# Forty-eight transposes that nobody reads, taken out of the router of each layer

### What is the reference?

```python
def hierarchical_moe(h, w_rg, b_rg, w_re, b_re, w_gate, w_up, w_down):
    B, S, D = h.shape                                   # 1, 512, 1024
    t = h.reshape(-1, D)
    lg = t @ w_rg + b_rg                                # 4 groups
    pg = jax.nn.softmax(lg, axis=-1)
    g_sel = jnp.argmax(lg, axis=-1)
    gate_g = jnp.take_along_axis(pg, g_sel[:, None], axis=1)
    le = (t @ w_re + b_re).reshape(-1, 4, 8)
    le_sel = jnp.take_along_axis(le, g_sel[:, None, None], axis=1)[:, 0]
    pe = jax.nn.softmax(le_sel, axis=-1)
    top_p, top_i = lax.top_k(pe, 2)
    wts = gate_g * top_p / jnp.sum(top_p, axis=-1, keepdims=True)
    eid = g_sel[:, None] * 8 + top_i
    comb = jnp.sum(jax.nn.one_hot(eid, 32) * wts[..., None], axis=1)
    y = jnp.zeros_like(t)
    for e in range(32):
        a = jax.nn.silu(t @ w_gate[e]) * (t @ w_up[e])
        y = y + comb[:, e:e + 1] * (a @ w_down[e])
    return y.reshape(B, S, D)

for i in range(2):                                      # the layers
    mix = (mla_mixer if i == 0 else multiscale_pool)(...)
    x = x + jnp.concatenate([mix, xa], axis=-1) @ w_o[i]
    x = x + hierarchical_moe(rmsnorm(x, g_ffn[i]), ...)
```

### What does the change do?

The function `busy` and its two calls in `router` are taken out; everything else stays. TensorE issues 48 instructions fewer in each layer and waits in their place.

```diff
-            def busy(n):
-
-                for _ in range(n):
-                    pe.transpose(bank(4)[:, 0:P], X[:, 0, 0:P], ident[:, :])
-
             def router(l):
 
-                busy(40)
                 pe.wait_ge(sem("assigned"), l + 1)
                 for t in range(NT + 1):
                     for s in range(min(t + 1, NT)):
                         ins = pe.matmul(banks[7][:, t * E:(t + 1) * E], (before if s == t else onesb)[:, :], AB[:, s, :],
                                         start=(s == 0), stop=(s == min(t, NT - 1)))
                 ins.then_inc(sem("ranks_full"), 1)
-                busy(8)
 
                 pe.wait_ge(sem("first_marks"), l + 1)
```

### Where does the old version spend its time?

How to read it: one execution, slowest core, us unless ns; L and a number is a source line. 1 busy time by engine, 2 the same in 40 slices (tenths; PEclk the granted TensorE clock), 3 DMA queues, 4 the chain that set the end, 5 groups by cost and what they waited for, 6 DMA issues and landing times. The chain is left out here.

```text
span 949.4 us, 12000 instructions
## 1 busy us (share of the span) xinstructions
PE 782.4 (82%) x4884; PEld 513.5 (54%) x4884; DVE 308.7 (33%) x599; ACT 242.9 (26%) x534; POOL 138.7 (15%) x166
## 2 busy tenths in 40 slices
PE   4998989899999997777770798899899997777850
PEld 3676445578765554443430687488655553444420
DVE  4146676913521111101017814513521111111106
ACT  4245666602211111101015404502211111111102
POOL 4010010400121111110005400200121110100000
PEclk9999999999999999999995799999999999999995
DMA  9800000075799999999987300185799999999926
GB/s 330 288 1 1 0 1 1 1 287 223 280 361 419 419 419 420 420 419 421 421 362 286 107 1 1 37 369 215 310 342 421 419 421 419 419 420 421 413 110 260
DMA packets 53049, 258.29 MB, mean 272 GB/s; under 512 B 13922, under 2 KB 14978, under 8 KB 27904
## 3 DMA queue, kind: packets, MB, share of 16 engines
q1 hardware_dynamic: 43808, 241.18, 62.5%
q0 software_dynamic: 9184, 16.31, 4.9%
HBM read 250.51 MB, written 23.20 MB: 288 GB/s over the span
## 5 line engine op out<-in xcount | busy, mean ns | idle before, releaser
L1644 PE MATMUL bank<-WE,T 128*64 128x256 f32 x1408 | 158.4, 380 | 25.1 <-DMA WE<-in_w_expert_up_dram 12.5
L1644 PEld LDWEIGHTS bank<-WE,T 128*64 128x64 f32 x1408 | 105.2, 137 | 84.2 <-issue 24.5
L1195 DVE TENSOR_TENSOR T<-bank,T 128x256 f32<-128x256 f32 x32 | 13.6, 424 | 246.3 <-ACT T L864 246.2
L1657 PE MATMUL bank<-WE,T 128*64 128x512 f32 x352 | 80.4, 598 | 15.5 <-ACT T L871 13.7
L578 POOL DMA_INDIRECT expert_rows<-T,SIDX x32 | 32.1, 1003 | 394.3 <-DVE T L1202 394.3
L1644 PE MATMUL bank<-WIN,T 128*64 128x256 f32 x640 | 72.4, 381 | 17.1 <-DMA WIN<-in_w_expert_gate_dram 9.0
L864 ACT ACTIVATE T<-bank 128x256 f32<-128x256 f32 x32 | 12.3, 384 | 249.6 <-PE bank L1644 249.6
L1644 PEld LDWEIGHTS bank<-WIN,T 128*64 128x64 f32 x640 | 47.5, 137 | 45.6 <-issue 16.4
L1202 DVE COPY T<-bank 128x512 f32<-128x512 f32 x32 | 22.1, 691 | 137.7 <-PE bank L1657 137.7
L1657 PEld LDWEIGHTS bank<-WE,T 128*64 128x64 f32 x352 | 25.0, 136 | 55.7 <-issue 38.2
L878 ACT ACTIVATE T<-bank 128x512 f32<-128x512 f32 x32 | 19.1, 597 | 134.0 <-PE bank L1657 134.0
(11 more groups left out here) (290 smaller groups left out, 1228.8 us busy)
## 6 DMA issues: line engine op xcount, KB each, us to landing
WE<-in_w_expert_gate_dram SPq DMA_DIRECT2D x44, 1024.0 KB, 23.9
WE<-in_w_expert_up_dram SPq DMA_DIRECT2D x44, 1024.0 KB, 22.8
WE<-in_w_expert_down_dram SPq DMA_DIRECT2D x44, 1024.0 KB, 23.1
WIN<-in_w_expert_gate_dram SPq DMA_DIRECT2D x20, 1024.0 KB, 24.4
WIN<-in_w_expert_up_dram SPq DMA_DIRECT2D x20, 1024.0 KB, 23.1
XN<-in_w_expert_down_dram SPq DMA_DIRECT2D x20, 1024.0 KB, 22.8
WE<-in_w_o_dram SPq DMA_DIRECT2D x4, 2048.0 KB, 24.2
xn_rows<-HT SPq DMA_DIRECT2D x8, 512.0 KB, 2.8
```

The lines of the kernel that those rows point to most:

```text
L1644: ins = pe.matmul(out_[half(e), :], XGT[:, b, k, half(e)], units[e][:, k * FE:(k + 1) * FE], start=(k == 0), stop=(k == KD - 1))
L1657: ins = pe.matmul(bank(6 + j)[half(e), :], AT[:, k, half(e)], units[e][:, k * D + j * 512:k * D + (j + 1) * 512], start=(k == 0), stop=(k ...
```

### How fast was the old version?

| what | value |
|---|---|
| time, median of 3 (lowest to highest) | 952.39 us (952.29 to 954.34) |
| the profiled execution, its time / its span | 951.11 us / 949.4 us |
| TensorE busy / VectorE / ScalarE / GpSimd, share of the span | 82% / 33% / 26% / 15% |
| TensorE, its granted clock over the whole run | 0.964 of full speed |
| L1584, the transposes that nobody reads | 96, median 273 ns each, between 249.2 and 677.1 us |
| layer 0, DMA share over 249 to 266 / 266 to 270 / 270 to 275 / 280 to 400 us | 1.01 / 0.70 / 0.87 / 1.01 to 1.02 |
| layer 1, DMA share over 679 to 684 / 684 to 689 / 689 to 694 / 699 to 850 us | 1.00 / 0.27 / 0.63 / 1.02 |
| layer 0, load for pair 3's gate issued, after gate of pair 0 | 269.90 us |
| TensorE busy, 280 to 310 / 400 to 500 us, share | 0.97 / 0.74 |

### Faster or slower?

New time over old: 1.0057, so slower.

The kernel became slower: 958.23 us (median of 20 executions, 953.95 to 959.57) against 952.0 us for the kernel before (median of 20, 950.24 to 954.34). The ratio is 1.0057 with a 95% interval of 1.0046 to 1.0069; 0.57% of 952 us is 5.4 us, the interval 4.4 to 6.6 us. The medians themselves lie 6.2 us apart; losses are given here by the ratio, whose interval covers that. The profiled execution took 956.8 us with a span of 955.1 us. One execution is left out of a ratio further down: of the ten with 24 transposes behind pair 3's down product one took 2118.07 us, the other nine 951.14 to 953.92 us.

A forecast was written before the change was run, and what follows sets the result against it. The prediction took a dependency chain from logits through VectorE's choice to pair 0's gate as the bound, not a busy engine; two layers losing about 2.3 us each, 4.6 us, gave 957.0 us, range 954.2 to 960.0.

The forecast's parts named there:

- The transposes hold nothing up: Before the ranks and gathering product: VectorE releases TensorE after 0.73 and 0.20 us idle, so removing the transposes frees nothing.
- The clock falls in the pause: Both layers' routers: TensorE idles 5.1 us from about 249.5 us in layer 0; clock halves just before the ranks.
- The clock returns 3.5 to 5.5 us into the product, a loss of 1.7 to 2.7 us per layer (2.3 with the ranks' part): Gathering product, 7.13 us at full clock: half clock for its first 3.5 to 5.5 us, ending 1.7 to 2.7 us later.
- The ranks at half clock add 0.1 to 0.2 us: Ranks, before the gathering product in each layer: slower at half clock, adding some 0.1 to 0.2 us.
- The delay is on the path to the end, through the load that waits for pair 0's gate product: Pair 3's load waits for pair 0's gate; DMA engines already starve there, share 0.27 over 684 to 689 us.
- Nothing gives it back: After the starved stretch, DMA engines stay full until the expert stage ends, so the delay of about 2.3 us per layer remains.
- The sum: Whole kernel: two layers of about 2.3 us each, 4.6 us slower in all, giving 957.0 us.
- The other way out: Router pause: clock stays up, or falls only at the ranks and returns at once; 952.4 us, chance 0.13 for within 0.2%.

### Why was the prediction right, and which term was too small?

The main cause of the measured loss is TensorE's clock. Without the 48 transposes TensorE pauses 5.1 us before the ranks (the small bf16 products that follow the choice of experts), the granted clock falls from 2.4 to 1.2 GHz, and the product behind them, which gathers the rows of pair 0, the first pair of experts, takes 10.09 us in layer 0 and 9.70 us in layer 1, instead of 7.13 us. Those 5.5 us arrive at the end about unchanged: the ratio of 1.0057 is 5.4 us (4.4 to 6.6).

- **The transposes hold nothing up.** Right. Removing them moved neither the ranks (254.65 to 254.66 us) nor the start of the gathering product (256.29 to 256.31 us); both wait for VectorE.
- **The clock falls in the pause.** Right, and somewhat early: I had it fall just before the ranks, from one pause in which it took 4.3 us. It fell 2.5 us into the pause in layer 0 and 1.7 us in layer 1. That has no price, since nothing runs there. The Trainium skill, in "TensorE: Matmul & The Clock Gate" under "What's actually happening", describes the gate as one whose default is the low clock and which activity releases. The traces agree in this: with 84 cheap bf16 products (4.86 us) in place of the 40 transposes and 18 in place of the 8, that other work kept the clock at 1.00 and the product at 7.13 to 7.14 us, and the time at that of the kernel before (ratio 1.0003).
- **The clock returns 3.5 to 5.5 us into the product, a loss of 1.7 to 2.7 us per layer (2.3 with the ranks' part).** This is the term that was mis-sized. It returned 6.0 us into the product in layer 0 and 5.2 us in layer 1, and the product lost 2.96 and 2.57 us. Layer 1 lies inside the bounds for the return and layer 0 outside. The one return read before the change, 5.1 us after steady work began, was nearer to the truth than the shorter ones which the bounds allowed for. The same section of the Trainium skill says that the point of return differs from one execution to the next, by about half a microsecond either way. Here the scatter was wider: over the profiled executions, one for each of several kernels, it came 3.6 to 6.0 us after TensorE had steady work again.
- **The ranks at half clock add 0.1 to 0.2 us.** Too much: the product starts 1.65 us after them, 1.64 before.
- **The delay is on the path to the end, through the load that waits for pair 0's gate product.** Right, and shown from both sides. With nothing taken out and 24 more transposes ahead of the gathering product, at full clock, pair 0's gate product came 2.14 us later in each layer and the kernel lost 4.1 us (2.8 to 5.5). The same 24 behind pair 3's down product held TensorE up by about 2.9 us in each layer, and the time rose by 0.4 us (-1.0 to 1.7). What differs is the state of the loads. Ahead of pair 0's gate all three ring slots for weights are taken and the DMA engines have nothing queued: in the 8 us from 267 us on they idled 1.8 us before and 4.7 us after the change. Behind pair 3 they have work queued (share 1.01 to 1.02 from 280 to 480 us), and TensorE waits for them later on.
- **Nothing gives it back.** Right as far as the intervals reach. With the transposes taken out in layer 1 alone the time rose by 2.1 us (0.7 to 3.5), for a delay of 2.18 us in that layer's profile.
- **The sum.** 4.6 us was predicted and 5.4 us measured; 957.0 us against a median of 958.23 us. The 0.8 us between the sums are mainly the mis-sized return of the clock (5.5 us of delay by the profile instead of 4.6).

The other way out, that the clock stays up because the pause is hardly longer than the 4.3 us seen, did not come about in any profile: with the 40 gone, the clock fell in every profiled pause of 5.1 us, five of five. But the 4.3 us are no limit in either direction. In the kernel before, the clock also fell around pauses of 2.0 and 2.2 us in the expert stage (at about 381.8 and 801.6 us), and in the long pause between the layers it held for 5.2 us with the change. So that the clock would fall in a pause of 5.1 us was likely, not certain.

What stays open is the worth of the 8 transposes behind the ranks. With the 40 ahead of the ranks alone kept, the clock stayed at 1.00 in layer 0 and fell in layer 1 of the profiled execution (product 8.83 us), while the time was 1.0001 of that of before (0.9984 to 1.0019). With the 8 alone kept, half of the loss remained (2.7 us, 1.1 to 4.2).

### What carries over to other kernels?

Before taking out work that nobody reads, look at the pause it leaves and at what runs behind it: here 40 transposes, 4.6 us of work that held nothing up, and 8 more behind the ranks kept 2.6 to 3.0 us off the next product in each layer. Ask then whether the delayed instruction releases a load for a queue that has run dry; the same 2 to 3 us cost their full length there and nothing measurable four pairs later. And work that keeps the clock up should end before the awaited result comes: extra work that delayed the start of the product by 2.14 us in each layer cost 4.1 us in all (2.8 to 5.5).

### What did the runs show of the hardware that was not expected?

- The pause before the clock fell had no fixed length. Counted from the end of TensorE's last long work, it fell 4.3 us after it in the kernel before (at 501 us), 2.5 and 1.7 us with the change, and just under 1 us (0.95) with the transposes taken out in layer 1 alone:

```profile
673.00:674.00 1.00, 0.61 (x6) 0.49 (x5) 0.59 (x3) 0.00 (x0) 0.00 (x0) 1.00 1.03 434
674.00:675.00 1.00, 0.00 (x0) 0.00 (x0) 0.83 (x6) 0.22 (x1) 0.00 (x0) 0.78 1.07 385
675.00:676.00 1.00, 0.00 (x0) 0.00 (x0) 0.90 (x4) 0.00 (x0) 0.00 (x0) 0.50 0.88 356
```

- It could also hold longer than any of these: between the layers of the kernel after, TensorE's last product ended at 499.43 us and the clock fell at about 504.6 us, 5.2 us later:

```profile
504.00:506.00 2.00, 0.00 (x0) 0.00 (x0) 0.00 (x0) 0.60 (x1) 0.00 (x0) 0.66 0.02 8
```

- And a pause of 2 us could be enough. In the kernel before, in layer 0's expert stage:

```profile
380.88 5.35 PE L1657 MATMUL bank<-XN,T 128*64 128x512 f32 x16 [2.02 <-issue]
```

```profile
380.00:382.00 2.00, 1.12 (x6) 0.64 (x8) 0.00 (x0) 0.00 (x0) 0.00 (x0) 0.94 1.00 418
382.00:384.00 2.00, 2.00 (x7) 0.66 (x5) 0.00 (x0) 0.00 (x0) 0.00 (x0) 0.50 1.01 422
384.00:386.00 2.00, 2.00 (x8) 0.60 (x6) 0.00 (x0) 0.00 (x0) 0.00 (x0) 0.71 1.01 422
```

  The down product took 5.35 us instead of 3.65, and one in layer 1 (at 801.70 us, behind a pause of 2.16 us) 5.28 us. In the kernel after, the same two products stood behind pauses of 2.15 and 2.37 us and took 3.65 us each, at full clock. So the length of the pause alone does not tell whether the clock falls. Here the DMA share stayed at 1.00 to 1.01, and no cost of these falls shows: layer 0's last down product began 238.6 us after the ranks, and 239.2 us with only the 40 kept, which had no such fall in that layer.
- It also fell with the 40 transposes in place, across two pauses of 0.75 and 1.13 us with only 0.4 us of small products between them.
- Its return took between 3.6 us (only the 40 kept, layer 1) and 6.0 us (the change, layer 0) of steady work. The spread of a kernel's times from one execution to the next (953.95 to 959.57 us with the change) is of the size of these differences, but only one execution of each kernel has a profile, so that they make up the spread is not shown. A part of it arises earlier: layer 0's ranks, ahead of which no delay of these edits stands, began anywhere between 254.65 and 257.90 us in the eight profiled executions.
